# Twelve input homes, the prompts' tile and the conditioning first, the other tiles' transposes and sums inside the first w_in stage

**Trace summary.** The page is one execution under the profiler, slowest core; times in us unless marked ns, Lnnn a source line. Parts: engine busy times, 40 slices in busy tenths (PEclk is TensorE's granted clock), DMA queues, the critical chain, the costliest instruction groups (busy, mean ns, idle before and its releaser), DMA issues.

```text
span 1472.2 us, 23401 instructions; the slowest of 8 cores (1460.1 to 1472.2 us)
## 1 busy us (share of the span) xinstructions
PE 1316.2 (89%) x7794; PEld 669.6 (45%) x7794; DVE 565.3 (38%) x1057; ACT 574.0 (39%) x848; POOL 89.4 (6%) x179
## 2 busy tenths in 40 slices
PE   1658988888999999999997998788999999999996
PEld 1434444555444444444443444445444444444445
DVE  1134785664651222221114487464561211111125
ACT  1336447778461111111126555878472111111112
POOL 3010000000001111100000000000000000000000
PEclk9658999899999999999999999999999999999997
DMA  9480423435055766643223232000033222332214
GB/s 164 130 122 30 73 44 62 69 59 84 4 87 87 123 106 116 114 78 55 43 40 50 66 65 44 15 2 2 1 58 58 52 46 47 58 54 40 40 25 172
DMA packets 34160, 95.15 MB, mean 65 GB/s; under 512 B 7680, under 2 KB 10880, under 8 KB 34048
## 3 DMA queue, kind: packets, MB, share of 16 engines
q0 software_dynamic: 24784, 74.82, 30.9%
q1 hardware_dynamic: 9264, 18.83, 4.1%
HBM read 157.96 MB, written 10.49 MB: 114 GB/s over the span
## 4 chain that ended last, share of the span: by engine, by line
PE 72%; DVE 9%; ACT 7%; issue 7%; DMA 5%; SPq 1%; DVEq 0%; ACTq 0%; POOLq 0%
PE PS L756 26%; PE PS L783 8%; PE PS L739 6%; PE PS L716 5%; PE PS L429 4%; PE PS L549 4%; PE PS L796 3%; PE PS L809 3%; ACT ARENA L970 3%; DMA STG<-xin 3%; PE PS L457 2%; PE PS L533 2%; PE PS L402 2%; PE PS L391 1%; PE PS L471 1%
## 5 line engine op out<-in xcount | busy, mean ns | idle before, releaser
L756 PE MATMUL PS<-HY,RING 128*128 128x512 bf16 x1728 | 378.9, 379 | 1.4 <-DVE ARENA L1376 1.4
L756 PEld LDWEIGHTS PS<-HY,RING 128*128 128x128 bf16 x1728 | 167.1, 98 | 202.8 <-issue 6.9
L980 ACT ACTIVATE XB<-PS 128x512 bf16<-128x512 f32 x132 | 70.7, 596 | 371.0 <-PE PS L756 330.5
L970 ACT ACTIVATE ARENA<-PS,NBA 128x1024 bf16<-128x1024 f32 x176 | 186.2, 1114 | 40.0 <-PE PS L534 38.5
L1376 DVE TENSOR_TENSOR ARENA<-PS,XB 128x512 bf16<-128x512 f32 x132 | 84.4, 684 | 224.9 <-PE PS L756 167.0
L852 ACT ACTIVATE SQ<-X 128x512 bf16<-128x512 f32 x120 | 72.9, 626 | 249.3 <-DVE X L1369 248.8
L1369 DVE SCALAR_TENSOR_TENSOR X<-PS,MOD,X 128x512 f32<-128x512 f32 x96 | 72.0, 750 | 217.0 <-PE PS L796 149.7
L549 PE MATMUL PS<-ARENA 128*128 128x129 bf16 x1408 | 124.8, 230 | 24.5 <-DVE TMPF L1326 23.5
L429 PE MATMUL PS<-HY,RING 128*128 128x512 bf16 x576 | 135.5, 385 | 6.5 <-DVE TMPF L1193 5.5
L783 PE MATMUL PS<-ARENA,RING 128*128 128x512 bf16 x576 | 127.9, 379 | 0.7 <-DVE ARENA L1376 0.7
L549 PEld LDWEIGHTS PS<-ARENA 128*128 128x128 bf16 x1408 | 86.9, 102 | 75.0 <-issue 71.9
(11 more groups left out here) (150 smaller groups left out, 1277.8 us busy)
## 6 DMA issues: line engine op xcount, KB each, us to landing
RING<-w_ffn_in POOLq DMA_DIRECT2D x44, 512.0 KB, 6.4
RING<-w_ada POOLq DMA_DIRECT2D x24, 512.0 KB, 9.2
STG<-w_ada POOLq DMA_DIRECT2D x24, 512.0 KB, 6.2
RING<-w_in POOLq DMA_DIRECT2D x18, 512.0 KB, 8.1
RING<-w_ffn_out POOLq DMA_DIRECT2D x16, 512.0 KB, 6.1
STG<-xin SPq DMA_DIRECT2D x12, 512.0 KB, 4.2
yout<-STG SPq DMA_DIRECT2D x12, 512.0 KB, 2.9
RING<-w_out POOLq DMA_DIRECT2D x8, 512.0 KB, 7.7
```

The lines of the kernel that those rows point to most:

```text
L756: ins = e.matmul(PS[:, base + t, :], slot[:, k, jj * 128:jj * 128 + 128], HY[:, k, tile(t)], start=(k == 0), stop=(k == 7))
L970: e.activation(out=EB[:, eb:eb + 2, :], in_=PS[:, sbk:sbk + 2, :], func=AF.Exp, scale=0.125, bias=NBA[:, U["nb"]:U["nb"] + 1]).then_inc(*p ...
```

**Starting point.**

| | before |
|---|---|
| time, median of 3 runs | 1473.02 us (1472.63 to 1569.68) |
| profiled execution: time | 1473.72 us |
| profiled execution: span of the slowest core | 1472.2 us |
| TensorE busy | 1316.2 us (89%) |
| VectorE busy | 565.3 us (38%) |
| ScalarE busy | 574.0 us (39%) |
| DMA queue of GpSimd, share of 16 engines | 30.9% (74.82 MB) |
| DMA queue of SyncE and others, share of 16 engines | 4.1% (18.83 MB) |

**Task.**

```python
def layer(x, l, cond, ...):
    sh1, sc1, g1, sh2, sc2, g2 = ada_modulation(cond, w_ada[l], b_ada[l])  # silu(cond) @ w + b
    h = rms_norm(x, norm1_g[l]) * (1.0 + sc1) + sh1
    p_pool, p_q, p_k, p_v, p_uv = split(h @ w_in[l])
    ...   # pooling | differential attention | spatial gating, then w_out and a SwiGLU FFN
```

**Change tried.**

- Each input chunk gets a home of its own (x_home): STG, POOLED and parts of the arena that are written later.
- SyncE loads the identity, the small vectors and chunks 0 to 3 first, and other constants after them. Chunks 4 to 7 are issued when the conditioning's piece 5 has landed, chunks 8 to 11 when w_in's piece 6 has.
- GpSimd issues the ring first. Its constants go in front of w_in's piece 7.
- TensorE turns chunks 0 to 3, then interleaves the eight conditioning pieces with the sums of tile 0. Inside the first w_in stage it turns the chunks of tile t + 1 and sums its squares, for t = 0 and 1. ScalarE and VectorE follow in the same order; ScalarE makes the affines of the next tile in the second half of a tile's stage.

The definition of the counters and the old loops that the new ones replace are left out below.

```diff
+    def stat_bank(tag, t):
+        return 5 if tag == ("n1", 0) else (6, 7, 5)[t]
+    def x_home(c):
+        if c < 2:
+            return STG[:, c, :].rearrange("p (i n) -> p i n", i=2)
+        if c >= 10:
+            return aview(A_KT, 14336, F32).rearrange("p (h n) -> p h n", h=4)[:, 2 * (c - 10):2 * (c - 10) + 2, 128:640]
+        if c == 6:
+            home = POOLED[:].rearrange("p j n -> p (j n)")[:, 0:2048].bitcast(F32)
+        else:
+            off = {2: A_VT, 3: A_VT + 4096, 4: A_QT, 5: A_UT}.get(c, A_SH + 2 * PADW * 4 + 4096 * (c - 7))
+            home = aview(off, 4096, F32)
+        return home.rearrange("p (i n) -> p i n", i=2)
...
 pe_program
+        def x_turn(c):
+            e.wait_ge(*x_in[c].at(c))
+            for half in range(2):
+                key = ("xT", c, half)
+                bk = next_bank()
+                for w in psum.take(key, bk):
+                    e.wait_ge(*w)
+                for kk in range(4):
+                    ins = e.transpose(PS[:, bk, kk * 128:(kk + 1) * 128], x_home(c)[:, half, kk * 128:(kk + 1) * 128], IDF[:])
+                ins.then_inc(*psum.fill(key))
...
+        for c in range(4):
+            x_turn(c)
         e.wait_ge(*act_sct.at("sct"))
         e.wait_ge(*memset_done.at("ones"))
-        for t in range(NT):
-            for m in range(8):
-                stat(("n1", 0), m, t)
         for j in range(8):
             ada(0, j, 6 + j % 2)
             if j > 0:
                 ada_turn(0, j - 1, 6 + (j - 1) % 2)
+            stat(("n1", 0), j, 0)
         ada_turn(0, 7, 7)
...
                 sgv_mm(l, t)
+                if l == 0 and t < 2:
+                    for c in range(4 * t + 4, 4 * t + 8):
+                        x_turn(c)
                 for half in range(2):
                     group(("p1", l, 0, half, t), ("in", l, 0), half * 128, t)
+                    if l == 0 and t < 2:
+                        for m in range(4 * half, 4 * half + 4):
+                            stat(("n1", 0), m, t + 1)
                 for cc in range(4):
                     v_mm(l, t * 4 + cc)
...
 act_program (before the layers: ev_x of chunks 0 to 3, eight squares, one root)
                 sgv_gelu(l, t)
+                if l == 0 and t < 2:
+                    for c in range(4 * t + 4, 4 * t + 8):
+                        ev_x(c)
                 for n in range(4):
                     if n < 2:
+                        if l == 0 and t < 2:
+                            for m in range(4 * n, 4 * n + 4):
+                                sq(("n1", 0), m, t + 1)
                         ev_pool(l, n, t)
+                    if n == 1 and l == 0 and t < 2:
+                        root(("n1", 0), t + 1)
...
-                    if later < NT:
-                        affine(l, 1, A1, 0, later, (2 * n, 2 * n + 1))
+                    if later < NT and (l == 1 or n >= 2):
+                        affine(l, 1, A1, 0, later, (2 * n, 2 * n + 1) if l == 1 else range(4 * n - 8, 4 * n - 4))
...
 dve_program
+        for j in range(8):
+            ada_row(0, j)
+            ada(0, j)
...
                 norm(0, 1, 0, range(8))
+                for c in range(4, 8):
+                    ev_x(c)
                 norm(0, 1, 1, range(8))
+                e.wait_ge(*const_sp.at("all"))
                 sgv_chain(0, 0)
+                for c in range(8, 12):
+                    ev_x(c)
                 norm(0, 1, 2, range(8))
...
 pool_program
             if key[0] == "in" and key[2] == 7:
                 l = key[1]
+                if l == 0:
+                    e.dma_start(out=ROPEC[:], in_=c_ropec).then_inc(*const_pool.up("ropec"))
+                    ...
+                    e.dma_start(out=PM[:], in_=c_pm).then_inc(*const_pool.up("all"))
+                    e.wait_ge(*psum.full(("xT", 3, 1)))
...
 sp_program
+        e.dma_start(out=IDF[:], in_=c_ident).then_inc(*const_first.up("ident"))
+        e.dma_start(out=SV.rearrange("p (a n) -> p a n", a=2), in_=sv_d.rearrange("a p n -> p a n")).then_inc(*const_first.up("sv"))
+        for c in range(4):
+            load_x(c)
...
+        e.wait_ge(*ring_in[slot_of[("ada", 0, 5)]].at(("ada", 0, 5)))
+        for c in range(4, 8):
+            load_x(c)
         for l in range(2):
             for cc in range(2):
...
+            if l == 0:
+                e.wait_ge(*ring_in[slot_of[("in", 0, 6)]].at(("in", 0, 6)))
+                for c in range(8, 12):
+                    load_x(c)
```

More of the change, by code:

```diff
@@ L223, in count @@
         return counts[name]
+    const_first = count("const_first", 16)
+    const_lam = count("const_lam", 16)
     const_sp = count("const_sp", 16)
+    x_in = [count(f"x_in{c}", 16) for c in range(12)]
     const_pool = count("const_pool", 16)
@@ L311, in build @@
     FO_LAST = [(m, t) for t in range(NT) for m in (6, 7)]
-    STAT_BANK = (6, 7, 5)
+    def stat_bank(tag, t):
[11 more added lines that the diff above has]
+        return home.rearrange("p (i n) -> p i n", i=2)
     def next_norm(l):
@@ L398, in stat @@
             if m == 0:
-                for w in psum.take(key, STAT_BANK[t]):
+                for w in psum.take(key, stat_bank(tag, t)):
                     e.wait_ge(*w)
             e.wait_ge(*act_sq.at((tag, t, m)))
-            ins = e.matmul(PS[:, STAT_BANK[t], :], ONES[:], SQB[state["sq"] % 4], start=(m == 0), stop=(m == 7))
+            ins = e.matmul(PS[:, stat_bank(tag, t), :], ONES[:], SQB[state["sq"] % 4], start=(m == 0), stop=(m == 7))
             state["sq"] += 1
@@ L578, in out_transposes @@
                 ins.then_inc(*psum.fill(key))
-        e.wait_ge(*const_sp.at("all"))
+        e.wait_ge(*const_first.at("sv"))
         psum.take(("sv",), 6)
@@ L605, in pe_program @@
                 ada_turn(0, j - 1, 6 + (j - 1) % 2)
+            stat(("n1", 0), j, 0)
         ada_turn(0, 7, 7)
         for l in range(2):
-            if l == 0:
-                e.wait_ge(*const_pool.at("all"))
             for t in range(NT):
@@ L631, in pe_program @@
                     group(("u", l, j, t), ("in", l, 7), j * 128, t)
+            if l == 0:
+                e.wait_ge(*const_pool.at("all"))
             sgv_gate(l, 0)
@@ L856, in root @@
             e.wait_ge(*psum.full(("stat", tag, t)))
-            e.activation(out=rstd(tag, t), in_=PS[:, STAT_BANK[t], :], func=AF.Ln, scale=1.0 / D,
+            e.activation(out=rstd(tag, t), in_=PS[:, stat_bank(tag, t), :], func=AF.Ln, scale=1.0 / D,
                          bias=EPSB[:]).then_inc(*psum.empty(("stat", tag, t)))
@@ L989, in ev_out, with ev_x @@
             e.activation(out=STG[:, cc % 2, 512:1024], in_=PS[:, psum.bank(key), :], func=AF.Copy).then_inc(*psum.empty(key))
+        def ev_x(c):
+            key = ("xT", c, 1)
+            e.wait_ge(*psum.full(key))
+            e.activation(out=X[:, 4:8, c * 128:(c + 1) * 128], in_=PS[:, psum.bank(key), :].rearrange("p (k n) -> p k n", k=4),
+                         func=AF.Copy).then_inc(*psum.empty(key))
         xb_ffn = []
@@ L997, in act_program @@
                      func=AF.Silu).then_inc(*act_sct.up("sct"))
+        for c in range(4):
+            ev_x(c)
+        e.wait_ge(*memset_done.at("ones"))
+        for m in range(8):
+            sq(("n1", 0), m, 0)
+        root(("n1", 0), 0)
         e.wait_ge(*dve_lam.at("sum"))
         e.activation(out=LAM[:, 4:8], in_=LAM[:, 0:4], func=AF.Exp).then_inc(*act_lam.up("exp"))
[L1000 to L1010, removed]
         for l in range(2):
@@ L1377, in ffn, with ev_x @@
             ffn_done.append(key)
+        def ev_x(c):
+            key = ("xT", c, 0)
+            e.wait_ge(*psum.full(key))
+            e.tensor_copy(out=X[:, 0:4, c * 128:(c + 1) * 128],
+                          in_=PS[:, psum.bank(key), :].rearrange("p (k n) -> p k n", k=4)).then_inc(*psum.empty(key))
         xr_user = [None] * 4
@@ L1394, in dve_program @@
         e.wait_ge(*psum.emptied(("sv",)))
+        for c in range(4):
+            ev_x(c)
+        e.wait_ge(*const_lam.at("lamv"))
         lv = TMPF[:, 0, :].rearrange("p (l b two n) -> p l b two n", l=2, b=2, two=2)
@@ L1405, in dve_program @@
             e.tensor_scalar(out=GSUB[:, l:l + 1], in0=SVT[:, 60 + l:61 + l], scalar1=1.0 - lam_init(l), scalar2=None, op0=ALU.mult)
[L1406 to L1413, removed]
         for l in range(2):
@@ L1517, in pool_program @@
     def pool_program(e):
[L1518 to L1526, removed]
         def ada_piece(j):
@@ L1538, in pool_program @@
                 l = key[1]
-                if l == 1:
+                if l == 0:
+                    e.dma_start(out=ROPEC[:], in_=c_ropec).then_inc(*const_pool.up("ropec"))
+                    e.dma_start(out=ROPES[:], in_=c_ropes).then_inc(*const_pool.up("ropes"))
+                    e.wait_ge(*memset_done.at("wpbd"))
+                    for lp in range(2):
+                        for g in range(4):
+                            r = slice((g % 2) * 64, (g % 2) * 64 + 64)
```

(22 more changed lines are left out.)

**Effect.** Run time went down by 1.5%.

The changed kernel takes 0.985 of the time of the kernel before (95% interval 0.9808 to 0.9893): medians 1452.32 and 1472.83 us.

A forecast was written before the change was run, and what follows sets the result against it. Transfers were to become the bound, about 14 MB taking some 90 us at 159 GB/s. Starting w_in some 43 us earlier, less 15 us given back, left 28 us net: 1445 us, range 1430 to 1461 us.

The forecast's parts named there:

- w_in starts some 43 us earlier: Start of w_in: 12 us after the last conditioning piece, at 62 to 67 us, where it was 108.10 us before.
- the 15 us given back in it: Inside w_in: moved turns, sums and later affines return 15 us of the 43, leaving 28 us net.
- 12 us of added work: First two w_in tiles: each takes four chunk turns (8 us) and sums with squares (4 us).
- a gap that tile 0 already had: From 122.96 us to the next gating at 131.4 us, before the change; 8 to 9 us of added work fit there.
- Transfers as the bound: First 160 us of the kernel: bytes stay at about 14 MB, so transfers become the bound, taking some 90 us.
- 159 GB/s: Transfer rate of a slice full of transfers in the profile before, used to price the about 14 MB.
- late chunks: Inside w_in: the next tile's eight affines, 0.82 us each, can only end after the sums and late input chunks.
- the last conditioning piece: Conditioning, ahead of w_in: last piece expected at 50 to 55 us, since it shares the engines with four chunks.
- The other side: Through w_in: chunks hold back pieces, gaps keep the clock at 0.50, 45 us of matmuls double; time 1490 us.
- the late first chunk: Start of the kernel before: first input chunks cost a 15.39 us wait beginning only at 12.36 us, behind the constants.
- the two homes: Input loading before: two homes refilled in turn, so the last chunk is turned only at 62.50 us.

The follow-up runs named there:

- Homes alone: Kernel before with only the twelve homes added; constants still first, turns and sums of all tiles ahead of the conditioning: 0.9921, 1465.32 us.
- constants behind alone: Kernel before with only the constants moved behind the input and the ring's first pieces; two old homes kept: 0.9918, 1465.95 us.
- the loading alone: Whole change, but turns and sums of all three tiles again ahead of the conditioning; twelve homes and constants behind kept: 0.9853, 1453.79 us.

**Why the prediction was nearly right, and what it had wrong.**

**The main cause.** The kernel became 1.5% faster (ratio 0.985, some 20 to 24 us) because the input lands earlier, and about four fifths of that has nothing to do with the new order of the work. With twelve homes and the constants behind the input, but all turns and sums still ahead of the conditioning, the kernel took 0.9853 of the time before: 20.9 us less, where two close variants of the full change took 25.6 us (cached values loaded ahead of the constants, one execution) and 27.0 us less (the next tile's affines made earlier) on the same chip. The fifth that is left to the new order rests on these differences and on the ends of the stage (133.2 against 138.6 us in the mean of eight cores); the ratios 0.985 and 0.9853 do not tell the two kernels apart. Homes alone gave 0.9921, constants behind alone 0.9918: about half of it each. With the loading alone the last chunk's turn moved on core 1 from 62.5 to 39.9 us, and the end of the third tile of the first w_in stage from 160.4 to 139.3 us.

**The size, right, and in part by luck.** 1445 us was forecast, 28 us less, in a range of 1430 to 1461; the median is 1452.3, the single times 1445.9 to 1455.4. On core 1 the gain was 28.0 us, but that was the slowest core of the kernel before; in the mean of eight cores the third tile of w_in ends 23.8 us earlier (157.0 and 133.2 us). The forecast that w_in starts some 43 us earlier was a little low on core 1 (47.7: full pace at 60.4 and not 108.1 us), the 15 us given back in it too low (20.4), and the two errors cancel: the third tile's value part starts 27.3 us earlier. That they cancel is luck.

**The step that failed: what is given back.** The prediction took 12 us of added work for each of two tiles and let 8 to 9 us of it fit into a gap that tile 0 already had, which gave 15 us. The work was over-priced: the turns were taken at the 1.95 us a chunk that they took ahead of the conditioning, each behind a wait for its transfer, and they run in w_in, between other products, at about 1 us a chunk (a mean of 274 ns a product against 411 ns; what makes them faster there was not tested); turns and sums lengthen the two tiles by 6.6 and 6.7 us, not 12. The gap was mis-read: none of the added work went into it. It is the time in which ScalarE copies the cached keys and values and makes the affines of the next tile; the new order starts these affines only after the sums, and the gap grew from 8.5 to 11.9 us behind tile 0, and one of some 3 us opened behind tile 1. TensorE waited 16.9 us for affines in w_in, against 10.8 us with the loading alone. The 13.3 us of turns and sums and 6.4 us of gaps are 19.7 of the 20.4 us. Moving the affines ahead of the value copies brought the gating of tile 1 forward by 5.4 us and won 1.4 us at the end of the stage, as the copies behind the next turns then came late: the wait moved on to the next tile.

**Transfers as the bound, right ahead of w_in and wrong inside it.** About 14 MB at 159 GB/s were to take some 90 us, and late chunks were to hold back the affines in w_in. Ahead of w_in transfers are still the bound: the chain of core 1 waits 21.62 us for chunks and 12.78 us for conditioning pieces. But the core moved 211 to 214 GB/s from 40 to 80 us and 15.29 MB in the first 80 us, the last conditioning piece was used at 47.3 us where 50 to 55 was forecast, and on none of the eight cores did TensorE wait for the input in w_in. The 159 GB/s was no ceiling. The kernel before had itself moved 204 GB/s (the last number) from 20 to 40 us:

```profile
20.00:40.00 20.00, 7.42 (x32) 5.94 (x32) 3.67 (x11) 4.83 (x7) 0.00 (x0) 1.00 0.90 204
```

The 159 GB/s were read from 90 to 110 us, where 3.17 of 3.19 MB came through GpSimd's queue (pieces of weights and the cached values); from 40 to 80 us of the changed kernel 4.71 of 8.51 MB came through SyncE's. The DMA engines' busy share was as full in both (1.06, and 1.01 to 1.05). Why the second mix moves more was not tested.

**The other side, not seen.** A clock of 0.50 through all of w_in was priced at some 45 us. The granted clock was 1.00 from 40 to 80 us, 0.74 from 80 to 100 us, around the gap behind tile 0, and 1.00 again from 100 to 140 us; the eight cores' third tiles ended within 3.2 us of each other.

**What the prediction did not ask.** It named the late first chunk and the two homes as waits, but counted one start of w_in for the whole change and did not ask what the loading alone would bring. By the runs, in the mean of eight cores, the interleaving starts w_in a further 26.6 us earlier and gives 21.2 us of it back: on core 1 the turns and sums take their time inside w_in too, and the affines wait behind them. Only 5.4 us remain.

**What to carry to other kernels.**

When a start is dominated by loads, first issue the bytes that the first work needs, and give each its own place; that won 21 us here with no change to the order of the computation, and reordering on top of it won some 5 more at the end of the stage. A gap on one engine is only free room if the engine that ends it stands still too: ask what fills the gap on the other engine before putting work into it. And price moved work by its duration in the place it moves to.

**What was not expected of the hardware.**

With the whole change but the constants first, four cores started their conditioning at 29 to 31 us and four at 40 to 41 us in the profiled execution, though all run the same program. The early ones are cores 0, 3, 4 and 7: one of each of the pairs 0 and 1, 2 and 3, 4 and 5, 6 and 7. From 12 to 18 us the early cores moved 206 to 229 GB/s and the late ones 155 to 169; core 0 moved 229 and core 1 155. In the other execution, of which only the spans are known, cores 4 and 7 were some 12 to 14 us longer than 5 and 6, so which core of a pair is early does not seem to be fixed. The Trainium skill's HBM Reference says in its section Specifications (TRN2) that the two cores of a domain share its bandwidth, about 716 GB/s, and get about 358 each when both stream. That fits one core of a pair gaining what the other loses, though no run here shows which cores share a domain; the even split does not hold in this stretch, and the sum of 384 GB/s for cores 0 and 1 is well below the page's. With the input issued at 2 us and not 10 to 12, all eight cores were within 2 us at the start of the conditioning (26.7 to 28.6 us).

In the chain of waits of the slowest core (core 2), the second longest step, a transfer of 21.55 us for the cached values, was worth nothing that the stage shows: when the transfer was issued earlier, ScalarE's next copy on core 1, which waits for the turns of the cached keys, came within 0.4 us of the same time.
